# Two early weight loads, a new home for output operands, and a split score-weighted product in a two-block transformer kernel

## The chip, the cores and the metric

The kernel runs on the 8 cores of one Trainium2 chip. The cores don't talk to each other: each computes 64 of the 512 output rows and the parts of the past that these rows need. The time is that of the slowest core, in device microseconds (us).

## The reference

Two layers, batch 1, 512 tokens, width 1024, all in float32. The first block is `x + concat(y_a, y_b, y_c) @ w_out` and a root-mean-square norm, where y_a is a chunkwise mLSTM, y_b a pooling branch and y_c attention over 256 memory rows. The second is, cut to what matters here:

```python
q, k, v, r, a_u, a_v, g_a, g_b = split(x1 @ w_in + b_in)
y_a = gelu(u) * (causal(w_s) mixed over layer_norm(gelu(a_v)))
o = gated_linear_attention(q, k, v, decay)        # 4 heads, v = x1 @ w_v + b_v
m = sigmoid(g_a) * y_a + sigmoid(g_b) * (norm(o) * silu(r))
h = layer_norm(alpha * x1 + m @ w_out2)
out = layer_norm(alpha * h + square(relu(h @ w_ff1)) @ w_ff2)
```

The scores of a core's 64 tokens against all 512 times v are computed as (scores times x1) times w_v, plus (the sum of the scores) times b_v. The first factor is the "score-weighted x1".

## The kernel before

Every core works through the first block for its tokens' past, then the second for its 64 rows. Many products run on split fp32r operands: a float32 matrix is split into a high part (`ACT.Copy` into fp32r, on ACT) and a low part (source minus high part, `lower`, on DVE), and the helper `three` (L649 to L651) issues three fp32r matmuls, high by high, high by low, low by high. Other products take plain float32 operands, for which the trace has two matmul records per call.

The **output products** (`w_out_products` on PE, `w_out_operands` on ACT and DVE, `add_w_out` on POOL) multiply Y by `w_out` with seven products of sums of quadrants, M1 to M7, and two plain ones for the middle group (m0, m1, with two weight blocks, WO+2 and WO+3). PE's order is M1, M2, m0, M5, m1, M3, M6, m0 (with WO+3), M7, m1 (with WO+3; between its two tiles the first x1 rows are turned), M4. Each left operand is split into a high and a low tile (`y_left`, in one of four slots that together fill the 32 KB a partition at XS). Quadrant sums of `w_out` are made by DMAs of POOL's queue that add onto a buffer in SBUF (`accum_op=ALU.add`), each issued when the split of the sum before it on that buffer is done: the one for M6 after M5's split, for M7 after M3's, for M4 after M6's. DVE's order behind M4's split is two folds into the residual (`wo_last_fold(4, t)`, L2184), a fold of M7 (`wo_part_fold`, L2176), the scaling of x1 rows (`x1_scale`, L2205, which needs ACT's squares and POOL's root) and, further on, the same for the last two row tiles.

The second block's weights come as 34 **own blocks** (`own_w`, 30 of 2 MB and 4 of 1 MB), in a fixed order, through a ring of 11 places of 16 KB a partition; `place_of` gives the place of each. All are issued from SP's queue by `load_own` (L2541), in program order, each behind the waits written ahead of it and behind the last use of the block that had its place. Blocks 0 to 7 are loaded up to the x1 norm, 8 to 12 behind the key product of head 1, those up to `LAST_PLACE` behind the key product of the last head (`full(sp, ("k2", H - 1))`), and the rest behind the last bank of the score-weighted x1 (`full(sp, ("bt", KC // 2 - 1))`).

Block 2 waits for the last w_out split (`sp.wait_ge(w_lo, ENDS)`), then SP issues the gate weights, waits for POOL's zeros (`zeros_set`), issues the bias rows and block 1. POOL sets these zeros after a wait for the first mean square of x1.

PE's order in the second block is: queries, low-rank gate, keys 0 and 1, a_u, a_v, keys 2 and 3, g_a, past and level scores, r, the score-weighted x1 (`weighted_x1`, L1199, with four score sums, L1203), v (`gla_values`, L1227), mixer, g_b, w_out2, ff1, ff2. The ff products are L1074.

Of the kernel before, what the change touches and what calls it, by code (L numbers as in the profile page):

```python
# [23 lines left out]
P = 128  # L24
# [99 lines left out]
def two_blocks(nc, a, out, m_spill):  # L124
# [42 lines left out]
    for i in (1, 0):  # L167
# [51 lines left out]
    YLH, YLL = ([at(f"y_left{i}_{s}", [P, 4, 256], XS + 8 * K1 * i + o, f32r) for i in range(4)]  # L219
# [66 lines left out]
             for h, o in enumerate((40, 48, 56, 64))]  # L286
    K2 = at("k2", [P, H, S], A + 16 * K1)
# [9 lines left out]
    PSUMS = at("score_sums", [P, H * OWN], A + 70 * K1)  # L297
# [8 lines left out]
    V_BIAS = at("v_bias_rows", [P, 2, GW], A + 66 * K1)  # L306
# [32 lines left out]
    with ctx:  # L339
        bank = [ctx.enter_context(nc.psum_tensor(f"bank{b}", [P, 512], f32)) for b in range(8)]  # L340

        def sem(name):
            return ctx.enter_context(nc.semaphore(name))
# [42 lines left out]
        v_bias_in, v_bias_zero = sem("v_bias_row_in"), sem("v_bias_zeros_set")  # L386
# [67 lines left out]
        WO_LEFT_SLOT = (0, 1, 2, 3, 0, 1, 2, 1, 2)  # L454
# [104 lines left out]
        place_of = [9, 8, 0, 1, 3, 2, 4, 9]  # L559
        EARLY_KEYS = len(place_of)  # L560
        place_of += [5, 0, 1, 3, 2]
        LATE = len(place_of)
        place_of += [6, 7, 4, 9, 5, 0]
        LAST_PLACE = len(place_of)
        place_of += [(10, 1, 3, 2, 6, 7, 4, 9, 5, 0)[(i - LAST_PLACE) % 10] for i in range(LAST_PLACE, len(streams))]
# [66 lines left out]
        def _(pe):  # L632
# [557 lines left out]
            def weighted_x1():  # L1190

                pe.wait_ge(own_scores, 1)
                for i in range(2): drained(pe, ("past", i))
                for c in range(KC):
                    key = ("bt", c // 2)
                    dst = take(c // 2, key) if c % 2 == 0 else bank[c // 2]
                    r = slice(256 * (c % 2), 256 * (c % 2) + 256)
                    for j in range(TT):
                        last = pe.matmul(dst[:, r], RES[:, j, tile_of(c)], PT[:, j, :], start=j == 0, stop=j == TT - 1)  # L1199
                    if c % 2: give(last, key)  # L1200
                dst = take(7, "sums")
                for j in range(TT):
                    last = pe.matmul(dst[32 * j:32 * j + 32, 0:H * OWN], ONES[:, 0:32], PT[:, j, :], start=True, stop=True)  # L1203
                give(last, "sums")
# [11 lines left out]
            def gla_values():  # L1216

                for i in range(4): drained(pe, ("bt", i))
                drained(pe, "sums")
                dst = [take(i, ("o", i)) for i in range(2)]  # L1220
                order = (0, 2, 1, 3)
                for g, k0 in own_blocks["v2"]:
                    w = own_w(g)
                    for kk in range(w.shape[1]):
                        k = k0 + kk
                        for h in order:
                            last = pe.matmul(dst[h % 2][half(h // 2), 0:DV], BT[:, k, OWN * h:OWN * h + OWN], w[:, kk, DV * h:DV * h + DV],  # L1227
                                             start=k == 0, stop=k == KC - 1)
                            if k == KC - 1 and h >= 2: give_used(last, ("o", h % 2), g)
                    if k < KC - 1:  # L1230
                        used(last, g)
                        pe.wait_ge(v_bias_in, 16 * TT)
                        for h in order:
                            pe.matmul(dst[h % 2][half(h // 2), 0:DV], PSUMS[:, OWN * h:OWN * h + OWN], V_BIAS[:, h // 2, DV * (h % 2):DV * (h % 2) + DV],
                                      start=False, stop=False)
# [66 lines left out]
        def _(act):  # L1302
# [273 lines left out]
            def w_out_operands():  # L1576
# [8 lines left out]
                wo_left_hi(4, M1)  # L1585
                wo_split(M3, M2)
# [4 lines left out]
                split(WO + 3)  # L1591
# [109 lines left out]

            for j in range(TT):

                b, n = full(act, ("past", j // 2)), min(P, PAST - j * P)
                ins = act.activation(PT[0:n, j, :], b[0:n, 256 * (j % 2):256 * (j % 2) + 256], ACT.Copy, scale=EXISTS[0:n, 0, j:j + 1])
                if j % 2: free(ins, ("past", j // 2))
            full(act, ("level", LEVELS // 2))
# [11 lines left out]
            ins = act.activation(PSUMS[:, :], b[:, 0:H * OWN], ACT.Copy)  # L1719
# [21 lines left out]
        def _(dve):  # L1741
# [476 lines left out]
            def w_out_operands():  # L2218
# [6 lines left out]
                for t in range(2): wo_first_fold(t)  # L2225
                wo_split(M3)
# [6 lines left out]
                split(WO + 3)  # L2233
# [121 lines left out]

            dve.wait_ge(k_decayed, 1)
# [12 lines left out]

            drained(dve, "a_u")  # L2370
# [74 lines left out]
        def _(pool):  # L2445
# [66 lines left out]
            pool.memset(V_BIAS[:, :, :], 0.0).then_inc(v_bias_zero, 1)  # L2512
            pool.wait_ge(v_bias_zero, 1)
            for j in range(TT):
                pool.dma_start(V_BIAS[32 * j:32 * j + 1, :, :], a["bias_rows"][2 * B_V:2 * B_V + 2, :].unsqueeze(0)).then_inc(v_bias_in, 16)
# [14 lines left out]
        def _(sp):  # L2530
# [63 lines left out]

            sp.wait_ge(w_lo, ENDS)
            load_own(2)
# [133 lines left out]
```

## Time and profile before

| | us |
|---|---|
| median of 3 runs | 535.42 |
| the three runs | 532.71, 535.42, 572.92 |
| the profiled execution | 531.1 |
| its span, slowest core (core 5) | 528.9 |
| PE busy on that core | 514.3 |
| DVE, ACT, POOL busy | 305.1, 223.3, 38.6 |

The span runs from the first to the last instruction of a core; the 2.2 us between it and the execution's own time lie around it. All profile rows below are of core 5 unless they say otherwise. The mean DMA rate over the span is 213 GB/s, with about 330 GB/s from 330 us to 515 us.

### The profile page before, as it was taken

The numbers are of one execution on the slowest core, as the hardware profiler recorded it, in microseconds if no ns is written. First come the engines' busy times: TensorE is split into PE (matmuls) and PEld (weight loads), VectorE is DVE, ScalarE is ACT, GpSimd is POOL, SyncE is SP. The second block draws the span as 40 slices with busy tenths as digits, with TensorE's granted clock in tenths as the row PEclk, the third lists the DMA queues.
The fourth block names the chain that finished last, engine by engine and source line by source line (L and its number), as shares of the span: only waits on it lengthen the run. The fifth ranks groups of instructions, "written<-read, shape, count | busy, mean of one in ns | idle before, by whom it ended". The sixth has DMA issues, their size and how long they took to land.

```text
span 528.9 us, 6784 instructions; the slowest of 8 cores (524.0 to 528.9 us)
## 1 busy us (share of the span) xinstructions
PE 514.3 (97%) x2749; PEld 383.0 (72%) x2749; DVE 305.1 (58%) x444; ACT 223.3 (42%) x298; POOL 38.6 (7%) x66
## 2 busy tenths in 40 slices
PE   8899999999999999999999999999999999999994
PEld 8788688888888888888888888883576774533331
DVE  2586869787878876677899867635336114300002
ACT  3686746667743316735356345438223002010100
POOL 0023100000000010000000102100000300200000
PEclk9999999999999999999999999999999999999998
DMA  8956797452222222220299776999989999999991
GB/s 189 356 206 220 193 321 185 99 194 79 81 80 81 79 81 56 106 92 11 78 281 186 136 246 200 320 328 355 348 297 321 327 333 311 300 359 340 342 344 66
DMA packets 13647, 112.77 MB, mean 213 GB/s; under 512 B 2092, under 2 KB 2924, under 8 KB 4528
## 3 DMA queue, kind: packets, MB, share of 16 engines
q1 hardware_dynamic: 11360, 101.28, 56.9%
q0 software_dynamic: 1888, 10.77, 10.1%
q8 instruction: 22, 0.36, 0.3%
q10 hardware_dynamic: 368, 0.28, 0.2%
q14 instruction: 9, 0.07, 0.1%
HBM read 112.06 MB, written 0.27 MB: 212 GB/s over the span
## 4 chain that ended last, share of the span: by engine, by line
PE 85%; DMA 10%; DVE 3%; ACT 1%; issue 1%; SPq 0%; POOLq 0%; DVEq 0%; POOL 0%
PE bank L649 19%; PE bank L651 19%; PE bank L650 19%; PE bank L1074 12%; DMA own_w<-in_w_own 6%; PE bank L1199 3%; DMA mem_k_w_and_mem_t<-in_first 3%; PE bank L1160 3%; PE bank L744 2%; PE bank L862 2%; DMA w_vo_sums<-in_vo_quadrants 1%; PE bank L1227 1%; DVE x_t_raw L1806 1%; PE bank L1109 1%; DVE qk L1908 1%
## 5 line engine op out<-in xcount | busy, mean ns | idle before, releaser
L649 PE MATMUL bank<-act_t_hi,w_hi 128*128 128x512 f32 x224 | 88.2, 394 | 1.3 <-DVE w_lo L1752 1.3
L651 PE MATMUL bank<-act_t_hi,w_lo 128*128 128x512 f32 x224 | 87.3, 390 | 0.0
L650 PE MATMUL bank<-act_t_lo,w_hi 128*128 128x512 f32 x224 | 87.2, 389 | 0.0
L1752 DVE TENSOR_TENSOR w_lo<-w_raw,w_hi 128x2048 fp32r<-128x2048 f32 (+1 forms) x22 | 43.8, 1998 | 23.9 <-ACT w_hi L1321 21.6
L649 PEld LDWEIGHTS bank<-act_t_hi,w_hi 128*128 128x128 f32 x224 | 42.1, 188 | 10.1 <-DVE w_lo L1752 1.7
L651 PEld LDWEIGHTS bank<-act_t_hi,w_lo 128*128 128x128 f32 x224 | 42.0, 188 | 8.9
L650 PEld LDWEIGHTS bank<-act_t_lo,w_hi 128*128 128x128 f32 x224 | 42.1, 188 | 8.4
L2416 DVE BATCH_NORM_STATS2 bn<-bank 128x6 f32<-128x512 f32 x2 | 1.4, 698 | 65.7 <-PE bank L1074 65.7
L1321 ACT ACTIVATE w_hi<-w_raw 128x2048 fp32r<-128x2048 f32 (+1 forms) x19 | 33.7, 1774 | 6.9 <-PE bank L651 6.9
L1074 PE MATMUL bank<-own_w,hidden_t 128*64 128x512 f32 x128 | 28.5, 595 | 1.7 <-DMA own_w<-in_w_own 1.7
L1074 PE MATMUL bank<-own_w,x_t_chunk 128*64 128x512 f32 x128 | 28.3, 595 | 0.0
L649 PE MATMUL bank<-w_hi,y_left_hi 128*128 128x512 f32 x72 | 28.2, 392 | 0.0
L1074 PE MATMUL bank<-own_w,h_t 128*64 128x512 f32 x128 | 28.1, 594 | 0.1
L651 PE MATMUL bank<-w_hi,y_left_lo 128*128 128x512 f32 x72 | 28.1, 390 | 0.0
L650 PE MATMUL bank<-w_lo,y_left_hi 128*128 128x512 f32 x72 | 28.0, 389 | 0.0
L1074 PEld LDWEIGHTS bank<-own_w,hidden_t 128*64 128x64 f32 x128 | 8.8, 137 | 20.0 <-issue 15.3
L1074 PEld LDWEIGHTS bank<-own_w,h_t 128*64 128x64 f32 x128 | 9.8, 137 | 16.3 <-issue 16.1
L1074 PEld LDWEIGHTS bank<-own_w,x_t_chunk 128*64 128x64 f32 x128 | 8.8, 137 | 17.0 <-issue 17.0
L1908 DVE SCALAR_TENSOR_TENSOR qk<-bank,vector_columns_sb,qk 128x511 f32<-128x511 f32 (+2 forms) x24 | 17.9, 747 | 4.2 <-ACT qk L1508 3.6
L1732 ACT ACTIVATE relu_rows<-bank 128x512 f32<-128x512 f32 x4 | 2.4, 597 | 39.2 <-PE bank L1074 39.2
L1529 ACT ACTIVATE y_left_hi<-y 128x1024 fp32r<-128x1024 f32 x9 | 9.4, 1055 | 22.1 <-PE bank L651 16.7
L649 PE MATMUL bank<-act_t_hi,k_w_hi 128*128 128x256 f32 x64 | 18.3, 285 | 0.0
(384 smaller groups left out, 1075.6 us busy)
## 6 DMA issues: line engine op xcount, KB each, us to landing
own_w<-in_w_own SPq DMA_DIRECT2D x30, 2048.0 KB, 16.7
w_raw<-in_w_blocks SPq DMA_DIRECT2D x19, 1024.0 KB, 5.4
w_vo_sums<-in_vo_quadrants POOLq DMA_DIRECT2D x4, 1024.0 KB, 8.7
w_out_sums<-in_wo_quadrants POOLq DMA_DIRECT2D x4, 1024.0 KB, 8.9
own_w<-in_w_own SPq DMA_DIRECT2D x4, 1024.0 KB, 32.0
w_vo_sums<-in_vo_quadrants SPq DMA_DIRECT2D x3, 1024.0 KB, 6.3
residual<-in_x SPq DMA_DIRECT2D x2, 1024.0 KB, 20.8
w_out_sums<-in_wo_quadrants SPq DMA_DIRECT2D x2, 1024.0 KB, 10.9
```

Source lines behind the costliest of these rows:

```text
L649: pe.matmul(dst, lh, rh, start=start, stop=False, skip_group_check=onto)
L650: pe.matmul(dst, lh, rl, start=False, stop=False, skip_group_check=onto)
L651: return pe.matmul(dst, ll, rh, start=False, stop=stop, skip_group_check=onto)
L744: last = pe.transpose(dst[:, tile_of(i)], src(i), IDENT[:, :])
L862: last = pe.matmul(dst[:, c:c + P + 1], PP[h % 2][:, w:w + P], V[:, i, h, :], start=i == 0, stop=i == j)
L1074: last = pe.matmul(dst[half(e), :], x, w[:, kk, 512 * e:512 * e + 512], start=fresh and k == 0, stop=bool(end) and k == KC - 1)
L1160: last = pe.matmul(dst[i][:, :], X1O[:, k, :], w[:, kk, 512 * i:512 * i + 512], start=False, stop=k == KC - 1)
L1199: last = pe.matmul(dst[:, r], RES[:, j, tile_of(c)], PT[:, j, :], start=j == 0, stop=j == TT - 1)
L1321: act.activation(WH[slot_of(n)][:, c0:w], raw_of(n)[:, c0:w], ACT.Copy).then_inc(w_hi, 1)
L1529: act.activation(wo_left(x)[0][:, :, :], wo_left_of(x), ACT.Copy).then_inc(x_hi, 1)
L1752: return dve.tensor_tensor(dst, src, hi.bitcast(f32), ALU.subtract)
L1908: ins = dve.scalar_tensor_tensor(QK[:, c, back:S], b[:, 0:S - back], col(C_CW + 8 * (3 - back) + c), QK[:, c, back:S], ALU.mult, ALU.add)
```

## The change

Three things change together.

1. The left operands of the output products get five slots instead of four: slots 0 and 2 in the first 16 KB at XS, slot 1 (of M2 alone) in the second, slots 3 and 4 in `act_t_lo`, which is idle in that stage. The second 16 KB at XS (place 4) is free when M2 is done. The split of block WO+3 is moved, on ACT and on DVE, ahead of M3's weight split (it was behind M6's). SP now issues own block 2 (into place 4) when M2 is done and the sum for M6 has landed, and block 3 (into place 0) behind the last w_out split, both ahead of the gate weights; block 1 follows the bias rows, block 4 waits for M7, blocks 5 and 6 for M4. `place_of` is rewritten to match. One block fewer (13 to 17 instead of 13 to 18) is issued between the last key product and the score-weighted x1, since `act_t_lo` (place 7) now holds the high part of x1 until that product is done.
2. POOL's zeros for the bias rows are set ahead of the wait for the first mean square of x1.
3. The score-weighted x1 is computed by `three` from split operands. ACT makes the high parts of x1 (four copies) and of the scores (one), DVE the low parts, in place over x1 and the scores. The score sums become one row, with `ONE` as the left operand and eight fp32r matmuls, and the bias of v one row with a single DMA, where four DMAs and a memset of 128 partitions stood.

```diff
-    YLH, YLL = ([at(f"y_left{i}_{s}", [P, 4, 256], XS + 8 * K1 * i + o, f32r) for i in range(4)]
+    YLH, YLL = ([at(f"y_left{i}_{s}", [P, 4, 256], home + o, f32r)
+                 for i, home in enumerate((XS, XS + 16 * K1, XS + 8 * K1, TURNED + 16 * K1, TURNED + 24 * K1))]
...
+    X1H = at("x1_hi", [P, TT, D], TURNED + 16 * K1, f32r)
+    X1L = at("x1_lo", [P, TT, D], A, f32r)
+    SCORES_H = at("scores_t_hi", [P, TT, H * OWN], A + 56 * K1, f32r)
+    SCORES_L = at("scores_t_lo", [P, TT, H * OWN], A + 71 * K1, f32r)
...
-        WO_LEFT_SLOT = (0, 1, 2, 3, 0, 1, 2, 1, 2)
+        WO_LEFT_SLOT = (0, 1, 2, 3, 0, 4, 2, 4, 2)
...
-        place_of = [9, 8, 0, 1, 3, 2, 4, 9]
+        place_of = [9, 8, 4, 0, 1, 3, 2, 9]
...
-        place_of += [5, 0, 1, 3, 2]
+        place_of += [5, 4, 0, 1, 3]
...
-        place_of += [6, 7, 4, 9, 5, 0]
+        place_of += [6, 2, 9, 5, 4]
...
-                pe.wait_ge(own_scores, 1)
-                for i in range(2): drained(pe, ("past", i))
+                pe.wait_ge(scores_lo, 1)
+                pe.wait_ge(x1_rows_lo, TT)
...
-                        last = pe.matmul(dst[:, r], RES[:, j, tile_of(c)], PT[:, j, :], start=j == 0, stop=j == TT - 1)
+                        last = three(dst[:, r], X1H[:, j, tile_of(c)], X1L[:, j, tile_of(c)], SCORES_H[:, j, :], SCORES_L[:, j, :],
+                                     j == 0, j == TT - 1)
...
-                    last = pe.matmul(dst[32 * j:32 * j + 32, 0:H * OWN], ONES[:, 0:32], PT[:, j, :], start=True, stop=True)
+                    pe.matmul(dst[0:1, 0:H * OWN], ONE[:, :], SCORES_H[:, j, :], start=j == 0, stop=False)
+                    last = pe.matmul(dst[0:1, 0:H * OWN], ONE[:, :], SCORES_L[:, j, :], start=False, stop=j == TT - 1)
...
                 wo_left_hi(4, M1)
+                split(WO + 3)
                 wo_split(M3, M2)
...
                 wo_split(M6, M5)
-                split(WO + 3)
...
+            act.wait_ge(x1_done, TT)
+            for j in range(TT):
+                act.activation(X1H[:, j, :], RES[:, j, :], ACT.Copy).then_inc(x1_rows_hi, 1)
...
+            act.wait_ge(own_scores, 1)
+            for i in range(2): drained(act, ("past", i))
+            act.activation(SCORES_H[:, :, :], PT[:, :, :], ACT.Copy).then_inc(scores_hi, 1)
...
                 for t in range(2): wo_first_fold(t)
+                split(WO + 3)
                 wo_split(M3)
...
                 wo_sum(M7)
-                split(WO + 3)
...
+            for j in range(TT - 1): x1_rows_lower(j)
...
+            for i in range(2): drained(dve, ("past", i))
+            dve.wait_ge(scores_hi, 1)
+            lower(SCORES_L[:, :, :], PT[:, :, :], SCORES_H[:, :, :]).then_inc(scores_lo, 1)
+            x1_rows_lower(TT - 1)
...
             pool.wait_ge(vo_lo, wo_count(M7))
+            pool.memset(BIAS_RAW[0:LO, :], 0.0).then_inc(zeros_set, 1)
             pool.wait_ge(squared, MT + TT + 1)
-            pool.memset(BIAS_RAW[0:LO, :], 0.0).then_inc(zeros_set, 1)
...
+            sp.wait_ge(*wo_done[M2])
+            sp.wait_ge(*wo_raw_of(M6)[1:])
+            load_own(2)
             sp.wait_ge(w_lo, ENDS)
-            load_own(2)
+            load_own(3)
...
             sp.wait_ge(x_lo, len(WO_LEFT))
             load_own(1)
+
             sp.wait_ge(*wo_done[M7])
-            load_own(3)
-            full(sp, ("wo", 6, 1))
             load_own(4)
```

## Rows read from the trace of the kernel before

**Rows 1.** Stretches of core 5: PE, PEld, DVE, ACT, POOL busy, clock, DMA share, GB/s

```profile
315.00:320.00 5.00, 5.00 (x24) 4.14 (x23) 3.25 (x3) 2.06 (x3) 0.74 (x3) 1.00 0.04 11
...
390.00:395.00 5.00, 5.00 (x31) 2.90 (x31) 2.18 (x2) 2.14 (x4) 0.00 (x0) 1.00 0.52 190
```

**Rows 2.** The chain that ended last, core 5: start us, us, what

```profile
338.31 0.96 PE bank L744 x8
...
413.26 14.01 PE bank L1199 x64
427.27 0.57 PE bank L1203 x8
...
489.90 30.18 DMA own_w<-in_w_own
```

**Rows 3.** Span and clock of core 0

```profile
core 0: 524.0 us, clock 0.996
```

**Rows 4.** SP's load issues (L2541) in three windows, with time to landing

```profile
L2541 SPq DMA_DIRECT2D own_w<-in_w_own x1: 328/328/328, 380.2 to 380.2; - x1
...
DMA to landing us min/median/max: 13.5/13.5/13.5
...
L2541 SPq DMA_DIRECT2D own_w<-in_w_own x2: 328/380/431, 391.9 to 392.3; - x2
...
L2541 SPq DMA_DIRECT2D own_w<-in_w_own x1: 328/328/328, 409.9 to 409.9; - x1
...
DMA to landing us min/median/max: 18.7/18.7/18.7
```

**Rows 5.** Issues of the adding DMAs on POOL: start us, us, line [idle before]

```profile
285.50 0.86 POOL L2492 DMA_DIRECT2D w_out_sums<-in_wo_quadrants  x1 [11.64 <-DVE w_lo L1752]
292.58 0.85 POOL L2492 DMA_DIRECT2D w_out_sums<-in_wo_quadrants  x1 [6.21 <-DVE w_lo L1752]
301.19 0.85 POOL L2492 DMA_DIRECT2D w_out_sums<-in_wo_quadrants  x1 [7.76 <-DVE w_lo L1752]
```

**Rows 6.** The same three DMAs: KB, us from issue to landing

```profile
w_out_sums<-in_wo_quadrants POOLq DMA_DIRECT2D x1, 1024.0 KB, 9.2
...
w_out_sums<-in_wo_quadrants POOLq DMA_DIRECT2D x1, 1024.0 KB, 8.7
...
w_out_sums<-in_wo_quadrants POOLq DMA_DIRECT2D x1, 1024.0 KB, 10.2
```

**Rows 7.** DMA queues from 309 to 310 us: packets, MB, share of 16 engines

```profile
q0 software_dynamic: 16, 0.13, 62.8%
q1 hardware_dynamic: 16, 0.26, 62.5%
```

**Rows 8.** ACT and DVE in order of time: start us, us, line, form [idle before]

```profile
312.83 1.90 ACT L1536 ACTIVATE w_hi<-w_out_sums 128x2048 fp32r<-128x2048 f32 x1
...
401.27 0.84 ACT L1705 ACTIVATE scores_t<-bank,token_exists 128x256 f32<-128x256 f32 x2 [7.22 <-PE bank L1173]
...
301.82 2.29 DVE L1752 TENSOR_TENSOR w_lo<-w_raw,w_hi 128x2048 fp32r<-128x2048 f32 x1
...
320.03 0.69 DVE L2176 TENSOR_TENSOR residual<-residual,bank 128x512 f32<-128x512 f32 x1 [1.78 <-PE bank L651]
...
336.83 1.29 DVE L2205 SCALAR_TENSOR_TENSOR residual<-residual,rstd,final_g_all 128x1024 f32<-128x1024 f32 x1 [0.60 <-POOL rstd L2460]
...
403.62 1.53 DVE L2363 TENSOR_TENSOR level_scores<-bank,level_masks 64x512 f32<-64x512 f32 x2 [4.13 <-PE bank L1186]
...
406.57 3.29 DVE L2367 TENSOR_REDUCE scores_t<-level_scores 64x256 f32<-64x1792 f32 x1
```

**Rows 9.** PE, 24 fp32r matmuls of 256 columns: the first, and the next after the last

```profile
257.10 0.28 PE L649 MATMUL bank<-probs_t_hi,v_mem_hi 128*128 128x256 f32 x1
...
259.93 0.40 PE L649 MATMUL bank<-pooled_hi,pool_w_hi 128*128 128x512 f32 x1
```

**Rows 10.** Low parts of 128x1024 on DVE: min/median/max ns

```profile
L1752 DVE TENSOR_TENSOR y_left_lo<-y,y_left_hi x9: 1214/1218/1226, 267.2 to 313.0; 128x1024 fp32r<-128x1024 f32 x9
```

More of the change, by code:

```diff
@@ L296, in two_blocks @@
     Q_ROWS = at("q_own_rows", [P, 2 * P], A + 39 * K1)
-    PSUMS = at("score_sums", [P, H * OWN], A + 70 * K1)
+    PSUMS = at("score_sums", [1, H * OWN], A + 70 * K1)
     PT = at("scores_t", [P, TT, H * OWN], A + 71 * K1)
@@ L305, in two_blocks @@
     HALF_PICK = at("half_picks", [LO + BIAS_ROWS, 8, OWN], A + 77 * K1, f32r)
-    V_BIAS = at("v_bias_rows", [P, 2, GW], A + 66 * K1)
+    V_BIAS = at("v_bias_row", [1, 2, GW], A + 66 * K1)
     LEVEL_MASK = at("level_masks", [P, LEVELS + 1, OWN], A + 75 * K1)
@@ L385, in two_blocks @@
         own_turned, x1_hi = sem("x1_t_chunk"), sem("x1_t_hi")
-        v_bias_in, v_bias_zero = sem("v_bias_row_in"), sem("v_bias_zeros_set")
+        x1_rows_hi, x1_rows_lo, scores_hi, scores_lo = (sem(s) for s in ("x1_rows_hi", "x1_rows_lo", "scores_t_hi", "scores_t_lo"))
+        v_bias_in = sem("v_bias_row_in")
         zeros_set, bias_in, bias_hi, bias_lo = (sem("bias_rows_" + s) for s in ("zeros_set", "in", "hi", "lo"))
@@ L557, in two_blocks @@
             streams.append(a["w_own"][i][:, 0:(k1 - k0) * (c1 - c0)].rearrange("p (k c) -> p k c", k=k1 - k0))
-        place_of = [9, 8, 0, 1, 3, 2, 4, 9]
+        place_of = [9, 8, 4, 0, 1, 3, 2, 9]
         EARLY_KEYS = len(place_of)
-        place_of += [5, 0, 1, 3, 2]
+        place_of += [5, 4, 0, 1, 3]
         LATE = len(place_of)
-        place_of += [6, 7, 4, 9, 5, 0]
+        place_of += [6, 2, 9, 5, 4]
         LAST_PLACE = len(place_of)
-        place_of += [(10, 1, 3, 2, 6, 7, 4, 9, 5, 0)[(i - LAST_PLACE) % 10] for i in range(LAST_PLACE, len(streams))]
+        place_of += [(7, 10, 0, 1, 3, 6, 2, 9, 5, 4)[(i - LAST_PLACE) % 10] for i in range(LAST_PLACE, len(streams))]
         def loads_of(i):
@@ L1231, in gla_values @@
                         used(last, g)
-                        pe.wait_ge(v_bias_in, 16 * TT)
+                        pe.wait_ge(v_bias_in, 16)
                         for h in order:
-                            pe.matmul(dst[h % 2][half(h // 2), 0:DV], PSUMS[:, OWN * h:OWN * h + OWN], V_BIAS[:, h // 2, DV * (h % 2):DV * (h % 2) + DV],
+                            pe.matmul(dst[h % 2][half(h // 2), 0:DV], PSUMS[0:1, OWN * h:OWN * h + OWN], V_BIAS[0:1, h // 2, DV * (h % 2):DV * (h % 2) + DV],
                                       start=False, stop=False)
@@ L1718, in _ @@
             b = full(act, "sums")
-            ins = act.activation(PSUMS[:, :], b[:, 0:H * OWN], ACT.Copy)
+            ins = act.activation(PSUMS[:, :], b[0:1, 0:H * OWN], ACT.Copy)
             free(ins, "sums")
@@ L2354, in _, with x1_rows_lower @@
             dve.tensor_scalar(VH[:, :], VH[:, :], MV[:, 0:1], RST[:, 0:1], ALU.subtract, ALU.mult).then_inc(vhat_done, 1)
+            def x1_rows_lower(j):
+                dve.wait_ge(x1_rows_hi, j + 1)
+                lower(X1L[:, j, :], RES[:, j, :], X1H[:, j, :]).then_inc(x1_rows_lo, 1)
+            for j in range(TT - 1): x1_rows_lower(j)
             dve.wait_ge(k_decayed, 1)
@@ L2511, in _ @@
             pool.wait_ge(own_scores, 1)
[L2512 to L2515, printed above, removed]
+            pool.dma_start(V_BIAS[:, :, :], a["bias_rows"][2 * B_V:2 * B_V + 2, :].unsqueeze(0)).then_inc(v_bias_in, 16)
             pool.dma_start(WST[:, :, :], a["w_s_own"]).then_inc(mixer_in, 16)
```

## The prediction

> **What bounds the kernel now.** I read the stretches first. From 260 to 395 us every one of the 27 windows of 5 us has PE at 5.00 of 5 us, with the clock at full speed; the first of two shown is 315 to 320, where DMA is at 0.04, the second 390 to 395, where it is at 0.52 [rows 1]. So in the output products and up to the last keys PE sets the pace, and DMA has room. The chain of waits says the same: it is PE without a break from there to 489.9, and then one transfer, issued at 489.90 and 30.18 us on its way [rows 2]. PE's last 2 us and the final norm follow. A load that waits 30 us has several others ahead of it, so core 5 ends when DMA has moved the last own block. The tail is bound by DMA on core 5, and nearly by PE too: core 0 ends at 524.0 [rows 3], and its chain is PE to the end.
>
> Between the two lies a gate. SP may issue block 13 only when PE has finished the last keys, and does so at 391.9; block 12, issued at 380.2, lands 13.5 us later, at 393.7 [rows 4], its packets being through a little before that. DMA is half idle in just that window [rows 1]. So DMA is not ahead of the gate and not behind it: whatever is loaded sooner ahead of 391.9 lengthens the hole and buys nothing, unless PE gets there sooner. Behind it, 21 blocks (13 to 33) remain before and after the change, and they set the end.
>
> **Part one, the two early loads.** Blocks 2 and 3 move into the output products. What they save is nothing, by the gate above: PE waits for no own block ahead of it. The price is what they collide with. SP issues both when the sum for M6 has landed, 285.50 + 9.2 = 294.7 [rows 5, 6], since M2 is long done and the last w_out split, now ahead of M3's, ends at about 292.2. That split is 2.29 us of DVE [rows 8], and it now stands ahead of M3's low part, so M7's adding DMA, which waits for that, is issued 2.3 us later: 292.58 + 2.3 = 294.9 [rows 5]. M3's own product starts on PE near 301, so the split itself stalls nobody. The 4 MB of loads and M7's add thus start together, and M4's add (301.19) queues behind M7's on POOL's queue.
>
> How do they share? In the us from 309 to 310 both queues are active, and each moves 16 packets in 62.8 and 62.5% of 16 engines [rows 7]: 0.63 us a packet, and one for one. A 1 MB add is 128 packets of 8 KB, 8 per engine, so 5.0 us by itself; of the 8.7 us of M7's [rows 6] 3.7 are start and receipt. In company, each of its packets is followed by one of a load: 10.0 us. Two loads have 16 packets of 16 KB per engine, as many as both adds, so the company lasts. M7's add lands at 294.9 + 3.7 + 10.0 = 308.6, which ACT asks for at about 307.5 and PE only at 317, no matter. M4's add lands 10.0 us later, at 318.6, where it landed at 311.4 before [rows 5, 6].
>
> ACT took M4's sum at 312.83 [rows 8], so its split is 5.8 us late. Queued behind it on DVE are the folds and the scaling of x1's rows. DVE idles 1.78 us at the fold of M7 [rows 8], which takes up that much; 4.0 us go on. The next idle stretches of DVE are short, and at the third row tile nothing is left: DVE's scaling ends at 336.83 + 1.29 = 338.12 [rows 8] and PE starts to turn that tile at 338.31 [rows 2]. So PE loses 4.0 us there, the gate moves by as much, and the end with it. Bounds: 0 if the adds lose nothing by company (M4's add then lands by 311.8); 8 if the loads go first at the pace of the tail, where blocks 13 to 17 land from 393.7 to 428.6 [rows 4], 7.0 us each: 294.9 + 3.7 + 14.0 + 10.0 = 322.6, less 314.6. I take 4.0, the one worked out from the only us that has both queues.
>
> On arbitration the Trainium skill has a rule ("DMA: Bandwidth & Descriptors", Queues, rings and completion order): an engine goes round the queues and drains a whole packet, typically 9 to 17 descriptors, from one before it turns to the next. If the profile's packets are such descriptors, an add's 8 on an engine would go in one piece; the row from 309 to 310 doesn't tell this from one for one, as its 16 engines may stand at different places. This is the second rival.
>
> **Part two, the zeros.** POOL's memset comes at M7's split (about 313) instead of behind the first mean square. SP's bias rows and block 1 follow some 6 us sooner. The bias rows then queue behind the two loads, and ACT needs them only after x1's squares. Nothing ahead of the gate waits for these DMAs on PE's side: 0, by the same full PE windows [rows 1]. Blocks 4 to 6 go out behind M7 and M4 as their predecessors did.
>
> **Part three, the split product.** Before: 14.01 us for 64 matmul records and 0.57 for the sums [rows 2]. After: 8 x 4 x 3 = 96 fp32r matmuls of 256 columns. 24 of these take 259.93 - 257.10 = 2.83 us, 0.118 each [rows 9], so 11.3 us: 2.7 less. The sums become 8 of them, 0.9 us: 0.4 more. The splits: four copies of x1 on ACT, about half of the 1.90 us of a 128x2048 copy each [rows 8], 4 us in all, lie in its 7.22 us of idle time ahead of the past scores [rows 8]; three low parts on DVE at 1.22 [rows 10], 3.7 us, in its 4.13 us of waiting for the level products [rows 8]. On the path are the last ones: the scores are done at 406.57 + 3.29 = 409.86 [rows 8]; a copy on ACT, 1.0; the low part of the scores, 1.22; the low part of the fourth x1 tile, 1.22, makes 413.3 and with three handovers about 413.6. PE came to the product at 413.26 [rows 2]: 0.3 us of a new wait. If the cover of the r product were gone, all 3.7 us would be bare. ACT's copy stands ahead of the gate's sigmoid and r's silu, which nobody needs before the product's end. PE gains 2.7 - 0.4 - 0.3 = 2.0 us.
>
> What is late next is DMA. Only blocks 13 to 17 are issued ahead of this product's end, no longer 18. Block 17, issued at 409.9, lands 18.7 later, at 428.6 [rows 4]; the product ends at 424.9 where it ended at 427.27 [rows 2], and block 18 goes out then, some 2 us before 17's packets are through. So DMA goes on nearly without a gap: 0.3 us, with bounds of 0 and, were the five blocks faster by half a us each, 2.5. PE's 2.0 us therefore don't shorten core 5: it waits for the last block that much longer. Were PE the bound there, it would be -2.0.
>
> **The sum.** +4.0 from M4's add, 0 from the early loads and zeros, 0 (0.3 rounded) from the split product: span 528.9 + 4.0 = 532.9, and with the 2.2 us around it 535.1, against the 531.1 of the profiled execution. That one is the lowest of those known; with 532.71 and 535.42 it makes a mean of 533.1, while the median of the three runs shown, 535.42, has 572.92 above it. On the footing of 533.1 I predict 537.0.
>
> **Rivals.**
> Whole adds first. If an engine drains M7's add, then load 2, then M4's add, M4's lands at 294.9 + 3.7 + 15.0 = 313.6 at the latest; that is inside the 314.6 up to which DVE's idle time covers, so PE loses nothing. With the 2.0 us of part three used by the cores that are PE-bound, 531 to 533. For it: the row can be read so. Against: loads issued a moment sooner could be drained first.
>
> Loads first, the slower end. SP's two loads go out at 294.7 and a hardware queue starts sooner than POOL's; if they hold the engines at the tail's pace, M4's sum lands at 322.6 and PE's turning of x1 stands for 8.0 us: 541. It decides wherever the landing passes 314.6. Against: the row from 309 to 310 shows no preference.
>
> A dry queue. If blocks 13 to 17 run faster without block 18 behind them, DMA idles up to 2.5 us until the product ends, and the whole tail moves: 536 without the stall of part one, 539.5 with it.
>
> The loads pay. If DMA's hole at 391.9 did not reset the count, two blocks sooner would be 2 x 7.0 us off the end: 519. Against it stands the gate.
>
> The split does not do what it says. At the 14.01 / 64 = 0.219 us of a float32 record, 96 would take 21.0 us, 7 more, and block 18 would go out 7 us later: 540.
>
> **How the numbers follow.** Chances: forecast 0.42, whole adds first 0.30, loads first 0.17, dry queue 0.05, loads pay 0.03, split slow 0.03. A change of 2%, 10.7 us, is about what a measurement of this kernel can tell from none. Faster by more is only "the loads pay": 0.03. Slower by more needs loads first and a dry queue together: 0.04. The range takes in whole adds first with its 2 us, and loads first with 1.5 us more: 530.5 to 542.5.
>
> **What would show it.** Right: M4's weight split on ACT some 5 us later than 312.83, PE waiting at the turning of the third x1 tile, the hole of DMA ahead of the gate wider, PE's product at about 11.3 us, block 18 issued at its end with DMA at full share, and more waits of PE for own blocks at the end. Wrong: M4's split in its old place, or PE gaining on the gate. A wait for an own block ahead of the gate, which I exclude, would break the argument that early loads buy nothing.

## The result

The change takes 539.51 us (median of 6 runs, 537.69 to 540.47) where the kernel before takes 534.17 (median of 6): a ratio of 1.0105, 95% interval 1.0085 to 1.0126. The forecast was 537.0 with a range of 530.5 to 542.5. So it is a small loss, less than 2%, but the interval leaves out 1. The profiled execution of the change took 540.47 us. Ratios are taken over undisturbed executions (of the six before, not those of 572.92 and 612.52 us), and in the last eight runs below, where most executions had some cores at a granted clock near 0.94, only the undisturbed cores, those whose clock stayed at 0.99 or more, are compared.

The spans of the eight cores come first [rows 3]. Before, the eight lay between 524.0 and 528.9 us, on average 526.4; now they average 534.0 and lie wider apart (the first, the slowest and the fastest are shown):

```profile
core 0: 532.7 us, clock 0.998
...
core 3: 538.7 us, clock 0.994
...
core 6: 529.3 us, clock 0.996
```

All further rows of the change are of core 3, the slowest. The stretches (busy time of PE, PEld, DVE, ACT and POOL, then clock, DMA share, GB/s) answer to [rows 1]:

```profile
310.00:315.00 5.00, 5.00 (x24) 4.14 (x23) 0.00 (x0) 0.31 (x1) 0.00 (x0) 1.00 1.01 293
315.00:320.00 5.00, 2.70 (x13) 1.96 (x12) 3.36 (x3) 2.55 (x2) 0.51 (x1) 1.00 1.02 265
320.00:325.00 5.00, 5.00 (x16) 3.94 (x15) 2.51 (x3) 1.91 (x1) 0.00 (x0) 0.66 0.80 261
325.00:330.00 5.00, 4.02 (x18) 3.01 (x17) 3.76 (x5) 3.05 (x6) 1.46 (x3) 1.00 0.99 279
...
335.00:340.00 5.00, 3.73 (x20) 3.17 (x21) 5.00 (x8) 3.04 (x4) 0.00 (x0) 1.00 0.01 3
...
395.00:400.00 5.00, 5.00 (x39) 4.47 (x40) 0.00 (x0) 0.66 (x2) 0.00 (x0) 1.00 0.42 180
```

The queues are now full from 300 to 320 us, where from 315 to 320 they stood all but empty (0.04). PE, once at 5.00 throughout, stops in three places between 315 and 340, and from 320 to 325 it works with a mean clock of 0.66. After that the queues stand empty for a while, and ahead of the gate they are thinner (0.42) than before (0.52). Loading sooner did move the work of DMA forward, and it came back as idle time of DMA. One row for 315 to 340 as a whole gives the price:

```profile
315.00:340.00 25.00, 20.09 (x87) 15.64 (x86) 19.30 (x25) 13.70 (x18) 2.94 (x5) 0.93 0.73 233
```

PE is idle for 25.00 - 20.09 = 4.9 us and loses 7% of 25 us, 1.75, to the clock: 6.7 us. Core 3's gate (the start of ACT's copy of the last keys) moved from 391.03 to 399.34, 8.3 us; 1.4 of these were there already at M6's adding DMA (issued at 287.68, before at 286.30). On the mean of the eight cores the same sum is 4.2 idle and 0.9 by the clock, 5.1 us, and the gate moved by 5.9 (390.4 to 396.3), of which 0.9 stood at M6's add (283.9 to 284.8). In e1 to e4 below, which keep nearly all of these moves, M6's add is issued at 283.8 to 284.2 on average, so these 0.9 us look like scatter and not like a price of the change.

The adding DMAs of M7 and M4, their issue on POOL, their time to landing, and the queues from 302 to 316 us (packets, MB, share of 16 engines) answer to [rows 5 to 7]:

```profile
296.96 0.85 POOL L2518 DMA_DIRECT2D w_out_sums<-in_wo_quadrants  x1 [8.42 <-DVE w_lo L1767]
303.90 0.85 POOL L2518 DMA_DIRECT2D w_out_sums<-in_wo_quadrants  x1 [6.08 <-DVE w_lo L1767]
...
w_out_sums<-in_wo_quadrants POOLq DMA_DIRECT2D x1, 1024.0 KB, 17.7
...
w_out_sums<-in_wo_quadrants POOLq DMA_DIRECT2D x1, 1024.0 KB, 17.9
...
q0 software_dynamic: 180, 1.34, 51.4%
q1 hardware_dynamic: 185, 2.77, 49.8%
```

The adds took 8.7 and 10.2 us before. For 14 us the two queues move 180 and 185 packets (1.34 MB in packets of 8 KB make 164, 2.77 MB in packets of 16 KB make 169; the rest are small): one for one, as the working had it. Who waits, in order of time on ACT, DVE, PEld and PE, answers to [rows 8]:

```profile
314.69 1.92 ACT L1544 ACTIVATE w_hi<-w_out_sums 128x2048 fp32r<-128x2048 f32 x1 [7.04 <-DMA w_out_sums<-in_wo_quadrants]
321.81 1.91 ACT L1544 ACTIVATE w_hi<-w_out_sums 128x2048 fp32r<-128x2048 f32 x1 [4.25 <-DMA w_out_sums<-in_wo_quadrants]
...
399.34 0.69 ACT L1674 ACTIVATE k<-bank,vector_columns_sb 128x512 f32<-128x512 f32 x1 [5.07 <-PE bank L657]
...
316.64 2.29 DVE L1767 TENSOR_TENSOR w_lo<-w_out_sums,w_hi 128x2048 fp32r<-128x2048 f32 x1 [7.73 <-ACT w_hi L1544]
...
319.64 0.19 PEld L655 LDWEIGHTS bank<-w_hi,y_left_hi 128*128 128x128 f32 x1 [2.69 <-DVE w_lo L1767]
...
319.67 0.47 PE L655 MATMUL bank<-w_hi,y_left_hi 128*128 128x512 f32 x1 [2.30 <-DVE residual L2191]
327.98 0.47 PE L655 MATMUL bank<-w_hi,y_left_hi 128*128 128x512 f32 x1 [0.98 <-DVE residual L2191]
336.27 1.16 PE L750 MATMUL bank<-ident,residual 128*128 128x128 f32 x8 [1.63 <-DVE act_t_lo L1767]
```

Read PE's waits in their place. They name a fold of the residual, which frees the bank that PE writes next, and on DVE that fold stands behind a low part: at 319.67 behind that of M7's weights (ended at 318.93; the weight load beside it names it), at 327.98 behind that of M4's. So both late sums stop PE: M7's at its own product, M4's at the product behind it (m1) and, as a consequence, at the turning of x1.

But these stops don't add up. The gate (399.34) comes 77.53 us behind the start of ACT's copy of M4's sum (321.81). On the other seven cores it is 77.51 to 77.54 us, whether PE had stopped at M7's product (cores 1, 4 and 7, for 1.78, 2.99 and 0.25 us) or not (cores 0, 2, 5 and 6). Before, where PE waits for no sum, the distance is 79.05 to 79.08. So on every core M4's sum alone sets the gate, once it is more than 1.5 us late; a stop at M7's product only takes up part of the one that comes behind it.

The chain that ended last has the same form as before [rows 2]; its last transfer is issued 6.1 us later and takes 3.7 us longer:

```profile
488.93 7.04 PE bank L1080 x32
495.99 33.83 DMA own_w<-in_w_own
```

And the product of part three: its first matmul, the first of the sums, and the first after the sums:

```profile
420.97 0.35 PE L655 MATMUL bank<-scores_t_hi,x_hi 128*128 128x256 f32 x1 [0.27 <-issue]
...
432.56 0.28 PE L1210 MATMUL bank<-scores_t_hi,one 128*1 128x256 f32 x1
...
433.47 0.49 PE L1145 MATMUL bank<-ident,u_gelu_rows 128*128 128x128 f32 x3
```

It takes 11.6 us, with 0.9 for the sums and 0.27 of waiting ahead of it (DVE ended the last low part at 420.87); the forecast had 11.3, 0.9 and 0.3. From the gate to the last copy of this product it is 33.4 us on the eight cores' average, where it was 35.4.

### The profile page after: what moved, and what is told of

The parts are those of the page before. It is cut to its first block, busy times and chain, and to the rows that moved or that the text cites. A ratio compares the mean times of both kernels' runs of the same rounds, so it can differ in the third digit from the quotient of the medians.

```text
span 538.7 us, 6855 instructions; the slowest of 8 cores (529.3 to 538.7 us)
## 1 busy us (share of the span) xinstructions
PE 516.0 (96%) x2781; PEld 382.7 (71%) x2781; DVE 310.5 (58%) x449; ACT 228.4 (42%) x303; POOL 35.9 (7%) x62
## 3 DMA queue, kind: packets, MB, share of 16 engines
q0 software_dynamic: 1792, 10.76, 10.2%
## 4 chain that ended last, share of the span: by engine, by line
PE 64%; DMA 19%; DVE 8%; issue 3%; ACT 3%; SPq 1%; POOL 1%; POOLq 0%; DVEq 0%; ACTq 0%
PE bank L655 13%; PE bank L657 13%; PE bank L656 13%; PE bank L1080 12%; DMA w_out_sums<-in_wo_quadrants 7%; DMA own_w<-in_w_own 6%; DMA residual<-in_x 5%; PE bank L1166 3%; DVE w_lo L1767 2%; PE bank L750 2%; PE bank L868 2%; PE bank L1235 1%; DMA w_vo_sums<-in_vo_quadrants 1%; DVE x_t_raw L1821 1%; PE bank L1115 1%
## 5 line engine op out<-in xcount | busy, mean ns | idle before, releaser
L1923 DVE SCALAR_TENSOR_TENSOR qk<-bank,vector_columns_sb,qk 128x511 f32<-128x511 f32 (+2 forms) x24 | 17.9, 747 | 4.2 <-ACT qk L1516 3.6
L1767 DVE TENSOR_TENSOR w_lo<-w_out_sums,w_hi 128x2048 fp32r<-128x2048 f32 x5 | 11.5, 2291 | 13.2 <-ACT w_hi L1544 13.2
L655 PEld LDWEIGHTS bank<-w_hi,y_left_hi 128*128 128x128 f32 x72 | 13.9, 194 | 6.9 <-DVE w_lo L1767 2.7
```

The lines of the kernel that those rows point to most:

```text
L655: pe.matmul(dst, lh, rh, start=start, stop=False, skip_group_check=onto)
L1767: return dve.tensor_tensor(dst, src, hi.bitcast(f32), ALU.subtract)
L1923: ins = dve.scalar_tensor_tensor(QK[:, c, back:S], b[:, 0:S - back], col(C_CW + 8 * (3 - back) + c), QK[:, c, back:S], ALU.mult, ALU.add)
```

## The experiments

Theory A: the whole loss is made between 300 and 340 us, by the two loads of 2 MB sharing the queues with M7's and M4's adds; the gate moves by it, and the end with the gate. Rivals: another move of part one costs (the earlier split of the last w_out block, block 1 behind 2 and 3); part three costs; the tail is at fault (one place less for blocks).

**Both loads behind M4's add** (e1). Only the semaphore changes:

```diff
             sp.wait_ge(*wo_done[M2])
-            sp.wait_ge(*wo_raw_of(M6)[1:])
+            sp.wait_ge(*wo_raw_of(M4)[1:])
             load_own(2)
```

> The changed kernel, but own blocks 2 and 3 wait for the landing of M4's sum instead of M6's, so no load runs beside an adding DMA. Theory A (the two loads and the adds for M7 and M4 share the DMA engines one for one, and their late landing stalls PE ahead of the last keys): the adds land some 9 and 10 us after issue again, ACT takes M4's sum near 313, SP's gate at the last keys goes back to 389 to 392 us, and the time is within 2 us of the kernel before (531 to 536). Theory B (the moved split of block WO+3, which delays M7's add by 2 to 3 us, is the cost by itself): still 5 us slower than before. Theory C (one block fewer ahead of the end of the score-weighted product leaves DMA dry): the gate is back in place, but the stretch from gate to end is 2 us or more longer than before, so 2 to 3 us slower.

Measured: 1.0119 [1.0093, 1.0145]. The adds came back to 8.6 and 8.5 us, and M4's sum was taken in time; yet the gate did not come back, as theory A had expected: it was at 396.9 on average. A new wait had taken the place of the old one. SP's order, and ACT's and PE's rows on core 6, show it (for PE: who was waited for, us in total, times, longest):

```profile
311.62 0.81 SPq L2564 DMA_DIRECT2D own_w<-in_w_own  x2
312.47 4.11 SPq L2624 DMA_DIRECT2D gate_w_raw<-in_gla_w_gate  x6
316.62 1.19 SPq L2627 DMA_DIRECT2D bias_rows_raw<-in_bias_rows  x2
...
330.87 0.63 ACT L1613 ACTIVATE bias_rows_hi<-bias_rows_raw 16x512 fp32r<-16x512 f32 x1 [11.00 <-DMA bias_rows_raw<-in_bias_rows]
...
PE bank L750 <- DVE act_t_lo L1767: 7.2, 1, 7.2
```

The gate weights and the bias rows, 32 KB each, now stand behind 4 MB of loads on the same queue, and ACT, in its own order, waits 11.00 us for the bias rows ahead of the high parts of x1's turned tiles, so PE stops 7.2 us. The adds were freed and the small transfers were caught. This run alone decides nothing on theory A.

**One load early, one behind M4's add** (e2):

```diff
             load_own(2)
             sp.wait_ge(w_lo, ENDS)
+            sp.wait_ge(*wo_raw_of(M4)[1:])
             load_own(3)
```

> The changed kernel, with only own block 2 early; block 3 waits for the landing of M4's sum. Theory A: a load has 8 packets per engine, as many as one add, so M7's add still takes 13 to 15 us, but M4's only 11 to 13 and lands 3 to 5 us earlier than with both loads; some 1 to 3 us slower than before, between the kernel before and the change. Theory B or C alone: no different from the change, 5 us slower.

Measured: 1.0049 [1.0030, 1.0069], half the loss. On core 5 M7's add takes 14.6 us and M4's 12.6 (issued 295.69 and 302.62, taken 310.25 and 315.26), and PE still stops 3.9 us at the turning of x1, where ACT waits 4.84 us for the bias rows. Four cores had their gate near 389.4, the other four near 396.5. On these four it comes 81.1 to 81.9 us behind M4's sum and not 77.5, so what is left of the loss there is made by the bias rows and no longer by the adds.

**The split of the last w_out block in its old place** (e3), so that M7's add is issued ahead of both loads and block 3 waits for the split:

```diff
-                split(WO + 3)
                 wo_split(M3, M2)
...
                 wo_split(M6, M5)
+                split(WO + 3)
```

> The changed kernel, with block WO+3's split back behind M6's on ACT and DVE. M7's add is issued 2 to 3 us earlier, ahead of block 2, and block 3 goes out only when that split is done, near 304 us. Theory A: block 2 runs beside M7's add and block 3 beside M4's, so M7's add takes 12 to 14 us from an earlier start, and M4's lands 2 to 4 us sooner than with the change; 1 to 4 us slower than before. Theory B: all of the loss is gone, within 1 us of before. Theory C: 5 us slower.

Measured: 1.0010 [0.9992, 1.0029], so nearly the whole loss is gone, with part three and the zeros as in the change. ACT takes M7's sum without a wait on all eight cores (at 307.35 on core 7). M4's is still late, but less so, and PE stops for 0.4 and 1.7 us on core 7. On six cores the gate is again 77.52 to 77.55 us behind it; on the other two, where it is hardly late or not at all, 78.53 and 79.07.

```profile
316.83 1.92 ACT L1544 ACTIVATE w_hi<-w_out_sums 128x2048 fp32r<-128x2048 f32 x1 [4.01 <-DMA w_out_sums<-in_wo_quadrants]
...
PE bank L750 <- DVE act_t_lo L1767: 1.7, 1, 1.7
PE bank L655 <- DVE residual L2191: 0.4, 1, 0.4
```

**The old product in the change** (e4), with parts one and two as they are:

```diff
-                        last = three(dst[:, r], X1H[:, j, tile_of(c)], X1L[:, j, tile_of(c)], SCORES_H[:, j, :], SCORES_L[:, j, :],
-                                     j == 0, j == TT - 1)
+                        last = pe.matmul(dst[:, r], RES[:, j, tile_of(c)], PT[:, j, :], start=j == 0, stop=j == TT - 1)
```

> The changed kernel with the score-weighted product as before, in float32 from unsplit operands (14.0 us and four sums), with the new places and loads. Theory A: the gate stays at 395 to 399 us; the product's end is 2 us later than with the change, so block 18 goes out later, and the time is that of the change or up to 2 us more (539 to 542). If the split product itself were the cost (its splits on ACT and DVE, its new wait): faster than the change by 3 to 5 us. Theory C: the product's end is what releases block 18, so 2 us more than the change.

Measured: 1.0115 [1.0094, 1.0136], the same as the change. The adds take 18.3 and 18.8 us on core 2, and on all eight cores the gate is 77.52 to 77.54 us behind M4's sum. So the loss is not part three's. Behind the gate this version shows what part three covers: with one place less and the old product, block 18 goes out later and the queues run thin (core 2, DMA share 0.56; the change on core 3 has 0.97 in the same window):

```profile
432.00:437.00 5.00, 4.67 (x44) 3.20 (x44) 1.35 (x2) 0.38 (x1) 0.00 (x0) 1.00 0.56 200
```

From the gate to the end it takes 136.9 us on average, where e1 to e3, measured beside it, take 135.2 to 135.5.

**Small transfers first, then both loads behind M4's add** (e6), the version of e1 without its new wait; the gate weights and the bias rows stand where the diff has dots:

```diff
             sp.wait_ge(*wo_done[M2])
-            sp.wait_ge(*wo_raw_of(M6)[1:])
-            load_own(2)
             sp.wait_ge(w_lo, ENDS)
-            load_own(3)
             ...
+            sp.wait_ge(*wo_raw_of(M4)[1:])
+            load_own(2)
+            load_own(3)
```

> The change as it is, but on SP the gate weights and the bias rows go out first and blocks 2 and 3 only behind M4's add, so that the loads meet neither the adds nor the small transfers. Theory A (the whole loss is M7's and M4's adds sharing their time with the loads, and the run with both loads late hid that because the bias rows then stood behind 4 MB): the two adds land in 8 to 10 us, ACT waits under 2 us for the bias rows, PE has no wait over 1 us at M7's and M4's products, the last two keys end at 389 to 392.5 us, and the ratio to the kernel before is 0.997 to 1.002. Rival B (the other moves of part one cost as well: the split of the last w_out block ahead of M3's product, block 1 behind blocks 2 and 3): the keys stay 2.5 us or more late with quick adds, and the ratio is 1.005 or more.

> The kernel with the gate weights and bias rows first and blocks 2 and 3 behind M4's add once more, for an interval: the cores that kept their clock ended at 524.1 to 527.0 us, beside 524.0 to 528.9 before. Theory A (only the meeting of the loads with the adds and the small transfers costs): ratio 0.997 to 1.002. Rival B (something else of part one costs): 1.005 or more.

Measured on cores 4 to 7 of the profiled execution, undisturbed: 527.0, 525.3, 524.1 and 526.5 us, 525.7 on average, beside 526.5 for the same four before. Over all executions the undisturbed cores average 526.2 us (32 spans) beside 526.4 (44) of the kernel before, measured with them, and in the second run 526.1 (4) beside 526.1 (38). Gates at 391.64, 389.44, 389.08 and 391.29, 390.4 on average, beside 390.1. On core 6 the adds take 7.9 and 8.7 us; the rows are POOL's issues, the landings, ACT's sums and bias rows, and three stretches:

```profile
291.00 0.85 POOL L2518 DMA_DIRECT2D w_out_sums<-in_wo_quadrants  x1 [8.42 <-DVE w_lo L1767]
298.38 0.85 POOL L2518 DMA_DIRECT2D w_out_sums<-in_wo_quadrants  x1 [6.53 <-DVE w_lo L1767]
...
w_out_sums<-in_wo_quadrants POOLq DMA_DIRECT2D x1, 1024.0 KB, 7.9
...
w_out_sums<-in_wo_quadrants POOLq DMA_DIRECT2D x1, 1024.0 KB, 8.7
...
304.64 1.90 ACT L1544 ACTIVATE w_hi<-w_out_sums 128x2048 fp32r<-128x2048 f32 x1
310.03 1.90 ACT L1544 ACTIVATE w_hi<-w_out_sums 128x2048 fp32r<-128x2048 f32 x1
317.87 0.63 ACT L1613 ACTIVATE bias_rows_hi<-bias_rows_raw 16x512 fp32r<-16x512 f32 x1
...
310.00:315.00 5.00, 5.00 (x24) 4.14 (x23) 4.33 (x5) 1.93 (x2) 0.00 (x0) 1.00 0.80 262
315.00:320.00 5.00, 5.00 (x24) 4.14 (x23) 2.39 (x4) 4.77 (x9) 1.52 (x4) 1.00 1.03 360
385.00:390.00 5.00, 5.00 (x39) 4.34 (x39) 0.00 (x1) 0.92 (x2) 0.00 (x0) 1.00 0.36 134
```

No wait stands behind any of the three rows of ACT, and PE is busy without a break from 300 to 345 us, on all eight cores of both runs. In the second run's profile cores 2 to 7 have a clock of 1.00 up to 390 us, and their gates, 389.48 to 391.89, are those of before. Theory A holds for the gate, and two rivals fall: the earlier split, the later block 1, the moved operands and the place less are all in this kernel, and gate and end are back. The last two rows say why the early loads pay nothing even so: the thin stretch at 315 to 320 us is filled (0.39 before on this core, 0.04 on core 5 [rows 1]), and the queues are thinner ahead of the gate instead (0.36, before 0.59).

**Part three alone** (e5), the kernel before with the split product, without the tenth place in the blocks between:

```diff
-        place_of += [6, 7, 4, 9, 5, 0]
+        place_of += [6, 4, 9, 5, 0]
```

> The kernel before with part three alone (the split product with hi and lo operands, the single row of sums, one bias row). As forecast: from the last keys' end to the last copy of the products 2.0 us less (35.4 to 33.4), and the end stays, since the own blocks set it: ratio 0.998 to 1.002. Rival one (PE sets the end there): ratio 0.995 to 0.997. Rival two (the four splits and four lowers on ACT and DVE hold up the masks and scores): the stretch is 36 us or more and the ratio over 1.003.

Two cores of the profiled execution were undisturbed: 527.6 and 523.9 us (525.8 and 526.6 before). From the gate to the last copy 33.42 us on both, 389.12 to 422.54 on core 7, where it was 35.42 there: the 2.0 us are real. From the gate to the end it is 136.7 and 134.8 us, before 136.9 and 136.6. Over all executions the undisturbed cores average 526.6 us (14 spans) beside 526.4 (44) of the kernel before: at the end no gain shows.

**The last keys ahead of the mixer's value product** (k1, run again as k7), a test of the gate. ACT and DVE follow in the same order, and SP sends blocks 13 and 14 behind the last keys and ahead of 11 and 12:

```diff
             rows_product("a_u", 2, own_x, B_AU)
-            mixer_values()
             for h in (2, 3):
                 for m in range(2): keys(h, m)
+            mixer_values()
```

> The kernel before with the last two heads' keys ahead of the 14.0 us of the value product of the mixer on PE (and ACT and DVE in the matching order), SP's blocks 13 and 14 behind the keys and ahead of 11 and 12. The claim under test is that the end hangs on the own blocks and these on the last keys' end. Theory A: the keys end some 14 us sooner (375 to 379 us), the thin stretch of the queues at 390 to 395 us (share 0.52, that is 2.4 us unused) is filled, and the end moves by that: ratio 0.994 to 0.997. Rival: the thin stretch only moves, because blocks 11 and 12 now wait for the places that the value product frees; ratio 0.998 to 1.003. Rival two: the score work, now with the value product ahead of it on PE, becomes the bound: last copy of the products over 3 us later than before and ratio over 1.004.

> The kernel before with the last two heads' keys ahead of the mixer's value product once more, for an interval. The thin stretch of the queues ahead of the gate was gone and the keys ended 14 us sooner, yet the cores that kept their clock ended at 524.6 to 526.3 us. If that is all there is to gain, because PE had only about 1 us idle between 300 and 510 us: ratio 0.996 to 1.000. If the gate was worth its whole 2.4 to 2.8 us: 0.993 to 0.996.

The gate comes 14 us sooner (374.49 on core 6), the queues stay full through 385 to 395 us, and the undisturbed cores of the two profiled executions end at 523.8 to 526.4 us, 525.4 on average over eight, against 526.4. All executions show less: in the first run 525.9 us (32 spans) beside 526.4 (44) of the kernel before, measured with them, in the second 526.2 (28) beside 526.1 (38). So 14 us at the gate buy half a us at the end, or nothing. What stops it is in core 6's chain; the rows are a stretch and the end of the chain:

```profile
390.00:395.00 5.00, 5.00 (x23) 1.69 (x25) 2.31 (x4) 0.58 (x1) 0.74 (x2) 1.00 0.98 334
...
497.17 20.62 PE bank L1074 x96
517.81 0.71 DVE bn L2416
```

No DMA stands at the end of it any more: PE works through its last 96 matmuls without a wait. Between 300 and 510 us PE was idle for 0.9 us before on this core. DMA had about 2.4 us to give at the gate (half of a 5 us window [rows 1]), PE less than 1.

**Three combinations**: the keys first with part three (k2); with part three, block 2 behind the old place of the split and block 3 behind M4's add (k5); and k5 with the old product and the tenth place (k6).

> The keys first, with part three of the change beside it. If the end hangs on the own blocks alone: the same ratio as the keys first without it, within 0.002. If the keys first leaves PE as the bound behind the gate, it is lower by up to 2.0 us (0.004): 0.990 to 0.995.

> The change with the last w_out block split behind M6's sum again and block 2 behind that split (about 301 us, as before), then the gate weights and bias rows, then block 3 behind M4's add (about 308 us), and the last two heads' keys ahead of the value product. It fills the thin stretch at 310 to 320 us (5.8 us unused before) with block 3, and has the shorter PE work of part three, but one place less for blocks behind the gate. If PE and the queues set the end together, each with some 2 us to give: ratio 0.993 to 0.998. If the lost place costs what the rest gives: 0.998 to 1.003.

> As the one before it, but with the product in full fp32 as in the kernel before, and so with the tenth place for blocks behind the gate: both thin stretches are filled, and PE's work is that of before. If the queues alone set the end: 5.8 and 2.4 us less of them, ratio 0.985 to 0.992. If PE sets it as much (1 us idle between 300 and 510 us): 0.996 to 1.000, as with the keys first alone.

The undisturbed cores of all executions average 527.8 us (36 spans) in k2, beside 526.4 of the kernel before; 527.6 (28) in k5 and 526.1 (36) in k6, beside 526.1. So none gains, and the two with part three are 1.3 to 1.5 us slower; k6, which differs from k5 by the old product and the tenth place, is not. Behind the sooner gate part three lacks that place: in k2 the queues of core 6 have shares of 0.70, 0.89 and 0.66 from 380 to 395 us. No version beats the kernel before.

## Why the prediction came out as it did

The table sets the experiments side by side. The gate is the mean and the latest of the cores, the span the mean; the times of the adds are of the core named in the text. "M4 to gate" runs from the start of ACT's copy of M4's sum to the gate.

| kernel | adds of M7, M4, us | M4 to gate | gate, us | span, us | gate to end | ratio |
|---|---|---|---|---|---|---|
| before | 8.7, 10.2 | 79.1 | 390.4, 392.1 | 526.4 | 136.0 | |
| the change | 17.7, 17.9 | 77.5 | 396.3, 399.3 | 534.0 | 137.7 | 1.0105 |
| e1, both late | 8.6, 8.5 | 81.7 to 89.0 | 396.9, 401.0 | 532.2 | 135.3 | 1.0119 |
| e2, one early | 14.6, 12.6 | 79.1 to 81.9 | 392.9, 396.9 | 528.4 | 135.5 | 1.0049 |
| e3, split back | M4 15.7 | 77.5 to 79.1 | 391.8, 394.4 | 527.0 | 135.2 | 1.0010 |
| e4, old product | 18.3, 18.8 | 77.5 | 395.1, 398.5 | 532.1 | 136.9 | 1.0115 |
| e6, small first (4 cores) | 7.9, 8.7 | 79.1 | 390.4, 391.6 | 525.7 | 135.4 | |

**The gate: right, from one side.** Whatever delays the last keys delays the end: the means of the gate spread over 6.5 us, those of the way from the gate to the end over 2.5. Loads ahead of it buy nothing, as the two stretches of e6 show. But the other direction, which the prediction didn't claim, fails: a gate 14 us sooner moves the end by half a us or by nothing, and on core 6 of k1 PE is then without a wait at the end. Not every one of the 27 windows has PE at 5.00, as the prediction says, but 26 (4.87 from 355 to 360 us); nothing hangs on it.

**The sharing one for one: right.** 164 and 169 full packets in 14 us, and in each 2 us of these both queues hold 36 to 65% of the engines' time. The prediction weighed a rule of the Trainium skill ("DMA: Bandwidth & Descriptors", Queues, rings and completion order): an engine drains a whole packet, typically of 9 to 17 descriptors, from one queue before it changes to the next. If the profile's packets are such descriptors, an add, once begun, would have gone in one piece of 8 on each engine; M7's, begun at 302 and with 5.0 us of packets, would by this estimate have been in by about 309. It landed at 314.7, so the trace doesn't bear out that reading, though it shows the engines' mean and not each of them.

**M4's add: right, path and size.** The forecast let M4's sum come 5.8 us late, took off 1.78 of idle time on DVE, and moved the gate by the other 4.0. On the mean of the cores ACT takes M4's sum at 318.8 us, where before it took it at 311.3: 7.5 late, less a slack of 1.5, is the 5.9 by which the gate moved, and 0.9 of it is the later M6. Two details were off. PE doesn't stop at the third row tile but sooner, at m1, whose bank is freed by the fold of M7 behind M4's low part, and at the second turning of x1. And 0.98 and 1.63 us on core 3 are only what M7's stop had left over; on core 0, without one, they are 2.82 and 1.63.

**M7's add: called no matter, and mis-sized.** From issue to landing it took 15.0 to 18.4 us, 16.5 on average, where the forecast had 3.7 + 10.0 = 13.7. The passage was about right (128 packets, at 164 in 14 us, make 10.9); too small is the term of 3.7 for start and receipt. On core 3 the add is issued at 296.96, and from 298 to 302 us only the loads' queue moves packets, at shares of 90.5 and 96.7%. The slack was smaller than it looked, too: from the landing to PE there are ACT's 1.92, DVE's 2.29 and a fold, 5.0 us in all, so a product that starts on PE at 317 needs its sum by 312. M7's did stop PE on four cores. For the gate it was no matter even so, as the constant 77.5 us show, except that M4's add follows it on POOL's queue. There luck helped: M4's landed 8.2 us behind M7's on average and not 10.0, which took back most of the 2.8 that M7's took too long.

**The zeros: 0, but not idle.** Where they are set sooner, SP can send the bias rows ahead of the loads, as e6 does. The prediction saw that the rows queue behind the loads and let it go at that; with both loads late it cost 11.00 us of ACT and 7.2 of PE.

**The split product: right**, with 11.6 us for 11.3 and 2.0 us gained on PE. At the end e5 shows nothing of it; e4 beside e1 to e3 says that it makes good the lost place, some 1.5 us.

**The number.** 539.5 lies in the range, 2.5 above 537.0 (the forecast's own terms, 533.1 + 4.0, make 537.1). The spans of the profiled execution are 7.6 us longer on average: 5.9 at the gate and 1.7 behind it, where the forecast had nothing. There all eight cores wait for own blocks, for 2.4 to 4.9 us in all; before it was 0 to 1.9. In the 50 us behind the gate the queues are as full as in e1 to e3 (mean share 0.96) but move 314 GB/s on average, there 320 to 323. Part of it can be the chip, as the kernel before, too, took 1.6 us longer in the executions set beside the change (533.3, the mean of four) than in those beside e1 to e4 (531.7, of ten); no run settles it.

## What to carry to other kernels

A transfer that is brought forward into a thin stretch has to be priced against every transfer that runs there, by the slack at the engine behind each (the chain of split, low part and product, not the landing), and against the small ones queued behind it. Stops of one engine in a row don't add up: look for the last wait that holds the path, here a distance that is the same on every core. And before all that, ask what resets the gain: here a gate that PE sets, so that sooner loads only moved a hole of DMA. Where two bounds stand within 1 or 2 us of each other, curing one gives no more than that.

## What the hardware showed besides

**A queue that starts second waits.** Alone an add has its first packet 1.5 to 2.5 us after its issue (before, M7's on core 3 and M4's on core 5). In the change it is 3.75 to 6.0 us on the eight cores, with the loads' packets alone on the engines meanwhile, and 4.75 to 6.75 on five cores of e2, though only 2 MB of loads are under way there. In e3, where M7's add is issued first, it is the load that waits, 4.5 to 5.0 us on four cores. By the first packet of the second queue the first had moved 71 to 86 packets on nearly all of these cores, of 16 KB or of 8 (41 on core 0 of the change). What holds the second back was not tried.

**A stop of PE can cost clock, and busy time hides it.** After the 2.30 us at M7's product the granted clock fell to half, from the upper of its levels (2.4 GHz) to the lower (1.2); core 3, us by us:

```profile
319.00:320.00 1.00, 0.33 (x2) 0.32 (x3) 1.00 (x2) 0.00 (x0) 0.51 (x1) 1.00 0.96 205
320.00:321.00 1.00, 1.00 (x5) 0.80 (x4) 1.00 (x2) 0.00 (x0) 0.00 (x0) 0.88 0.78 201
321.00:322.00 1.00, 1.00 (x4) 0.78 (x3) 0.26 (x1) 0.20 (x1) 0.00 (x0) 0.50 0.28 86
322.00:323.00 1.00, 1.00 (x4) 0.81 (x3) 0.00 (x0) 1.00 (x1) 0.00 (x0) 0.50 0.98 246
323.00:324.00 1.00, 1.00 (x3) 0.73 (x3) 0.25 (x1) 0.72 (x1) 0.00 (x0) 0.50 0.74 311
```

PE starts 3 or 4 matmuls in each of the last three, at full clock nearly 5 (24 in 5 us), and counts as fully busy all the while: the busy time hides this loss and the clock beside it shows it. In e1, around its stop of 7.2 us, the stretch from 335 to 340 us has a clock of 0.54. The length of the stop alone doesn't decide it: in the change the clock fell on cores 1, 3, 4 and 5, after stops of 3.19, 2.30, 2.99 and 2.14 us, and stayed at 1.00 on cores 0 and 7, after 2.82 and 3.29. Nor did these 1.75 us move the gate: it is 77.5 us behind M4's sum on all of these cores, as without that loss PE would only have waited the longer for M4's sum.
